# Gates and output projections of a decoder layer: three reduced-precision passes replaced by one plain f32 pass, weights prefetched into freed page buffers

## The chip, the cores and the metric

The program runs on one core of one Trainium2 chip. A core has five engines that run side by side and wait for each other through semaphores: TensorE (PE, matrix products; its weight loads are shown as PEld), VectorE (DVE), ScalarE (ACT), GpSimd (POOL) and SyncE (SP), which here issues nearly all DMAs. The metric is the device time of one execution in microseconds; it is the median of several runs.

## The reference

One decoder layer over 1024 prompt tokens and 8 x 4 sample tokens, 1056 tokens of 1024 features, in float32. What matters here is the line that joins the attention branch and the gated branch, and what feeds and follows it:

```
h = x * (1.0 + sc1) + sh1
q, k, v, logf, u, gv, ga, gg = _mixer_inputs(h, w_in, b_f, gln_g, gln_b)
a = fox_fn(q, k, v, logf)
gm = gmlp_fn(u, gv)
m = (jax.nn.sigmoid(ga) * (a @ w_ao) + jax.nn.sigmoid(gg) * (gm @ w_go)) @ w_o
x = _layernorm(ALPHA * x + (1.0 + g1) * m, ln1_g, ln1_b)
```

`ga` and `gg` are two products of `h` (1024 features) with 1024 columns of `w_in` each; `w_ao` and `w_go` are 512 x 1024, `w_o` is 1024 x 1024. Behind it come a router and a mixture of experts.

## The kernel before

The program is a row of stages, each a block with its own code on each engine and a barrier at its end: modulation, input projections, gated branch, prompt attention, sample attention (`attend_sample`), the stage of this change (`mix`), the output product with its layer norm and router logits (`mixer_out`), then routing, experts and the final combine. Features lie on the 128 partitions: `g.hT` (8 chunks of 128 features), `g.aT` and `g.uT` (4 chunks each) stand side by side in `g.arena`, 1056 columns a chunk, one per token.

`attend_sample` goes through 8 sequences of 32 cache pages, half a sequence a unit. SP loads 16 key pages into `k_pg` and 16 value pages into `v_pg` (128 partitions x 16 x 512 floats each) for every unit, and waits before each load until the pages there have been used: keys until TensorE has transposed them (`t_full`), values until TensorE has multiplied with them (`pv_done`). Behind the last unit comes a chain of small steps on TensorE, VectorE and ScalarE that joins the parts; its last instruction, the copy in L1382, writes the sample columns of `g.aT`.

`mix` computes the gates, their sigmoids and the sum into `mT`. The tokens are cut into 3 column blocks of 352 (`BLK`). The outer loop runs over column blocks `j`, the inner one over the 8 row blocks `n` of 128 output features. For each of the 24 steps TensorE makes 24 products of a 128 x 128 weight with 128 x 352 values: 8 for each of two gates and 4 for each of two output projections. Each product is three matmuls on operands of type float32r, since weights and values are split into a rounded part `hi` and the rest `lo`:

```
for k, (w, v) in enumerate(((w_hi, x_hi), (w_hi, x_lo), (w_lo, x_hi))):
    last = nc.tensor.matmul(out, w[p][:, at], v[:, x, :], ...
```

The split is made inside the stage. SP loads the weights of a step in three pieces into `w_raw` (L1482, L1485), anew for each column block; ScalarE rounds each piece to `w_hi` (L1530, the first in L1538), VectorE subtracts to get `w_lo` (L1545). At the start of every column block ScalarE rounds the values to `x_hi` (L1461), and VectorE and GpSimd make `x_lo` (L1467). After the products ScalarE takes the sigmoids (L1534), VectorE multiplies (L1556) and GpSimd adds into `mT` (L1571). The results take four PSUM banks a step, in two sets `b`; TensorE waits for `used[b]` before it writes a set again. Ahead of the stage `m.start(...)` sets semaphores to 1 on GpSimd and runs a barrier.

`mixer_out` multiplies `mT` with `w_o` (L1677): per tile of 128 tokens two halves of 8 matmuls of 128 x 512. SP issues at its start, in this order, `w_o` in two halves (L1641), eight modulation rows (L1645, L1647), the norm's parameters (L1651), router weights (L1653, L1657) and the tokens' tiles of `x` (L1662). TensorE makes both halves of tiles 0 and 1 and then waits for GpSimd's `h2` of tile 0 (L1816), which comes from VectorE's chain over tile 0 (L1763 on the rows, then L1781 to L1601).

Of the kernel before, what the change touches and what calls it, by code (L numbers as in the profile page):

```python
# [895 lines left out]
def attend_sample(nc, io, g, ps):  # L896
# [13 lines left out]
    with ExitStack() as ctx:  # L910
# [9 lines left out]
        k_pg, v_pg = m.sb("k_pg", [P, KS, DA]), m.sb("v_pg", [P, UP, DA])  # L920
# [18 lines left out]
        q_new, k_new, v_new = (m.sb(n, [NS, DA]) for n in ("q_new", "k_new", "v_new"))  # L939
        new_in = m.sem("new_in")  # L940
        parts_m, parts_l = m.sb("parts_m", [DEC_B, 9, R]), m.sb("parts_l", [DEC_B, 9, R])
        parts_w = m.sb("parts_w", [DEC_B, 9, R])
# [35 lines left out]
        with nc.Block() as block:  # L978
            @block.sync
            def _(sp):  # L980
                sp.dma_start(table_in_order[:], io["page_table"].rearrange("b n -> (b n)").rearrange("(a n) -> a n", a=1))\
                    .then_inc(table_in, 16)
                sp.dma_start(q_new[:], g.q_rows).then_inc(new_in, 16)
                for dst, src in ((k_new, io["new_k_sample"]), (v_new, io["new_v_sample"])):
                    sp.dma_start(dst[:], src[0].rearrange("b s h d -> (b s) (h d)")).then_inc(new_in, 16)
# [35 lines left out]
                for first in (0, 2):  # L1021
                    values(DEC_B - 1, 1, first)

# [82 lines left out]
            def _(pe):  # L1106
# [123 lines left out]
                flat = parts_w[:].rearrange("b n r -> b (n r)")  # L1230
# [27 lines left out]
            def _(dve):  # L1258
# [89 lines left out]
                parts = "b (n r) -> b n r"  # L1348
                link(nc.vector.tensor_copy(parts_m[:], ps[0:DEC_B, 1, 0:9 * R].rearrange(parts, r=R)))
                link(nc.vector.tensor_copy(parts_l[:], ps[0:DEC_B, 2, 0:9 * R].rearrange(parts, r=R)))  # L1350

                link(nc.vector.tensor_reduce(top[:], parts_m[:].rearrange("b n r -> b r n"), AX.X, ALU.min))
                nc.vector.tensor_tensor(parts_m[:], top[:].unsqueeze(1).to_broadcast([DEC_B, 9, R]), parts_m[:],
                                        ALU.subtract).then_inc(shifted, 1)
                dve.wait_ge(c_act, 2)
                link(nc.vector.tensor_tensor(parts_l[:], parts_l[:], parts_w[:], ALU.mult))
                link(nc.vector.tensor_reduce(total[:], parts_l[:].rearrange("b n r -> b r n"), AX.X, ALU.add))
                link(nc.vector.reciprocal(total[:], total[:]))
                nc.vector.tensor_tensor(parts_w[:], parts_w[:], total[:].unsqueeze(1).to_broadcast([DEC_B, 9, R]),
# [26 lines left out]
            def _(act):  # L1386
# [22 lines left out]
                nc.scalar.activation(parts_w[:], parts_m[:], ACT.Exp).then_inc(c_act, 1)  # L1409


def mix(nc, io, g, ps, mT):

    KA = DA // P
    LH = KD * P  # L1420
    PIECES, QUARTERS, QC = 3, 4, 4
    F32R = mybir.dt.float32r
    STEPS = KD // 2
    with ExitStack() as ctx:
        m = Mem(nc, ctx, "mix")
        w_raw = [m.sb(f"w_raw{p}", [P, LH]) for p in range(PIECES)]
        w_hi, w_lo = ([m.sb(f"w_{n}{p}", [P, LH], F32R) for p in range(PIECES)] for n in ("hi", "lo"))

        x_hi, x_lo = (m.sb(f"x_{n}", [P, QUARTERS * QC, BLK], F32R) for n in ("hi", "lo"))
        sg = [m.sb(f"sg{i}", [P, 2, BLK]) for i in range(2)]  # L1430
        raw_in, hi_done, lo_done, w_used = (m.sems(n, PIECES) for n in ("raw_in", "hi_done", "lo_done", "w_used"))
        x_hi_done, x_lo_done = m.sems("x_hi_done", QUARTERS), m.sems("x_lo_done", QUARTERS)

        gated, used, added = (m.sems(n, 2) for n in ("gated", "used", "added"))

        seen = m.sems("seen", QUARTERS)
        sp_seen, pool_seen = m.sem("sp_seen"), m.sem("pool_seen")
        gate_v = io["w_in"][0].rearrange("(k p) n -> p k n", p=P)
        out_v = [w[0].rearrange("(k p) n -> p k n", p=P) for w in (io["w_attn_out"], io["w_gmlp_out"])]
        mT_flat = mT[:].rearrange("p k n -> p (k n)")  # L1440

        m.start(lo_done + w_used + used + added)

        def steps(eng, block_start, body):

            with eng.Fori(0, 3) as j:
                block_start(j)
                with eng.Fori(0, STEPS) as pair:
                    for b in range(2):
                        body(j, pair, b, KD * j + 2 * pair + b)  # L1450

        def quarter(q, j):

            src, first = ((g.hT, 0), (g.hT, QC), (g.aT, 0), (g.uT, 0))[q]
            return src[:, first:first + QC, bass.ds(j * BLK, BLK)]

        def split_hi(eng, copy, q, j):

            eng.wait_ge(w_used[1 if q < 2 else 2], START + KD * j)
            eng.sem_inc(seen[q], 1)  # L1460
            copy(x_hi[:, q * QC:(q + 1) * QC, :], quarter(q, j)).then_inc(x_hi_done[q], 1)  # L1461

        def split_lo(eng, tensor_tensor, q, j):
            at = slice(q * QC, (q + 1) * QC)
            eng.wait_ge(x_hi_done[q], j + 1)
            eng.sem_inc(seen[q], 1)
            tensor_tensor(x_lo[:, at, :], quarter(q, j), x_hi[:, at, :].bitcast(F32), ALU.subtract)\  # L1467
                .then_inc(x_lo_done[q], 1)

        with nc.Block() as block:  # L1470
            @block.sync
            def _(sp):
                def body(j, pair, b, n):
                    column = (2 * pair + b) * P
                    for p in range(PIECES):

                        sp.wait_ge(lo_done[p], START + n)

                        sp.sem_inc(sp_seen, 1)
                        raw = w_raw[p][:].rearrange("p (k n) -> p k n", n=P)  # L1480
                        if p < 2:
                            sp.dma_start(raw, gate_v[:, :, bass.ds(column + (COL_GA, COL_GG)[p], P)]).then_inc(raw_in[p], 32)  # L1482
                            continue
                        for o in range(2):
                            sp.dma_start(raw[:, o * KA:(o + 1) * KA, :], out_v[o][:, :, bass.ds(column, P)])\  # L1485
                                .then_inc(raw_in[p], 16)

                steps(sp, lambda j: None, body)

                sp.wait_ge(lo_done[0], START + 3 * KD)  # L1490
                sp.dma_start(w_raw[0][:].rearrange("p (k n) -> p k n", n=P), gate_v[:, :, COL_GA:COL_GA + P])\
                    .then_inc(raw_in[0], 32)

            @block.tensor
            def _(pe):
                def product(j, out, p, w_chunks, x_first):

                    for i, c in enumerate(w_chunks):
                        at, x = slice(c * P, (c + 1) * P), x_first + i
                        if x % QC == 0:  # L1500
                            pe.wait_ge(x_lo_done[x // QC], j + 1)
                        for k, (w, v) in enumerate(((w_hi, x_hi), (w_hi, x_lo), (w_lo, x_hi))):
                            last = nc.tensor.matmul(out, w[p][:, at], v[:, x, :], start=(i == 0 and k == 0),  # L1503
                                                    stop=(i == len(w_chunks) - 1 and k == 2))
                    return last

                def body(j, pair, b, n):
                    pe.wait_ge(used[b], START + STEPS * j + pair)
                    for p in range(2):
# [3 lines left out]
                    for o in range(2):  # L1513
                        last = product(j, ps[:, 4 * b + 2 + o, 0:BLK], 2, range(o * KA, (o + 1) * KA), KD + o * KA)
# [898 lines left out]
```

## Time and profile before

| what | before |
|---|---|
| median of 3 runs | 2108.95 us (2108.65 to 2120.86) |
| span of the profiled execution | 2103.6 us |
| TensorE busy | 1718.4 us, 82% |
| VectorE busy | 732.0 us, 35% |
| ScalarE busy | 431.1 us, 20% |
| GpSimd busy | 285.6 us, 14% |
| mean granted TensorE clock | 0.888 |
| `mix`: first to last matmul | 1055.30 to 1344.09 us |
| `mixer_out`: first SP issue, first matmul | 1347.58, 1355.65 us |

The span is measured from the first to the last instruction of one profiled execution; the runs' times hold something around it, 5.35 us by the median. Matmuls are pipelined: the duration shown for one is longer than the distance from one to the next, so rates are taken from start times and counts. The granted clock is a share of 2.4 GHz: 1.00 is the upper level, 0.50 the lower one of 1.2 GHz.

### The profile page before, as it was taken

The page shows a single profiled execution, that of the slowest core. Times are in us where ns is not written, and L with a number is a line of the kernel's source. Part 1 is how long each engine was busy: PE and PEld are TensorE (multiplying, and loading weights), DVE is VectorE, ACT ScalarE, POOL GpSimd, SP SyncE. Part 2 cuts the span into 40 slices and gives each one's busy share as a digit, 9 for nine tenths or more (in the row PEclk, how much of TensorE's full clock was granted, in tenths as well). Part 3 has the DMA queues.
Part 4 walks back from the last instruction along what each step waited for, and adds up shares of the span by engine and source line. Part 5 has one row for each costly group of instructions (what it writes and reads, how often), then busy time and mean ns, then how long its engine had stood idle before and what let it go on. Part 6 is the DMA issues. An engine that isn't in the chain of part 4 may idle for free. (4 is left out here: it accounts for less than half of the span.)

```text
span 2103.6 us, 30608 instructions
## 1 busy us (share of the span) xinstructions
PE 1718.4 (82%) x11079; PEld 1064.3 (51%) x11079; DVE 732.0 (35%) x1167; ACT 431.1 (20%) x755; POOL 285.6 (14%) x392
## 2 busy tenths in 40 slices
PE   5999998789886988888599999799448898789920
PEld 3444446444444656555399999644224343344410
DVE  2110119344553433343354554254421111111138
ACT  1000011244432222222043343101101111011113
POOL 0000010100002111110032231022300000000034
PEclk8999999777777999999699999999769989899965
DMA  8323420000005999999354545521059878879944
GB/s 309 116 101 103 162 85 3 1 1 0 0 0 172 385 387 387 387 387 387 109 141 120 143 115 134 191 87 70 26 199 313 280 255 283 290 258 325 306 156 155
DMA packets 276134, 385.44 MB, mean 183 GB/s; under 512 B 18220, under 2 KB 175549, under 8 KB 276054
## 3 DMA queue, kind: packets, MB, share of 16 engines
q1 hardware_dynamic: 262904, 336.85, 47.7%
q0 software_dynamic: 8560, 30.97, 4.3%
q10 hardware_dynamic: 4608, 16.78, 2.0%
q8 instruction: 41, 0.67, 0.1%
q14 instruction: 21, 0.17, 0.0%
HBM read 354.48 MB, written 30.07 MB: 183 GB/s over the span
## 5 line engine op out<-in xcount | busy, mean ns | idle before, releaser
L2097 PE MATMUL ps<-we_w_gu,ex_xT 128*128 128x512 f32 x512 | 256.2, 659 | 57.0 <-DMA we_w_gu<-w_exp_up 55.4
L326 PE MATMUL ps<-w_w,g_arena 128*128 128x512 f32 x512 | 228.4, 605 | 7.6 <-issue 4.0
L2097 PEld LDWEIGHTS ps<-we_w_gu,ex_xT 128*128 128x128 f32 x512 | 106.8, 212 | 202.9 <-issue 200.6
L1503 PE MATMUL ps<-mix_x_hi,mix_w_hi 128*128 128x352 f32 x576 | 188.7, 328 | 18.5 <-DVE mix_x_lo L1467 16.8
L1503 PE MATMUL ps<-mix_x_hi,mix_w_lo 128*128 128x352 f32 x576 | 186.9, 324 | 0.0
L1503 PE MATMUL ps<-mix_x_lo,mix_w_hi 128*128 128x352 f32 x576 | 186.5, 324 | 0.0
L1133 PE MATMUL ps<-g_ident,sat_k_pg 128*128 128x128 f32 x1024 | 129.0, 280 | 42.7 <-DMA sat_k_pg<-cache_k 38.7
L326 PEld LDWEIGHTS ps<-w_w,g_arena 128*128 128x128 f32 x512 | 97.6, 193 | 127.2 <-issue 125.9
L1133 PEld LDWEIGHTS ps<-g_ident,sat_k_pg 128*128 128x128 f32 x1024 | 113.9, 144 | 75.6 <-issue 70.1
L1545 DVE TENSOR_TENSOR mix_w_lo<-mix_w_raw,mix_w_hi 128x1024 fp32r<-128x1024 f32 x73 | 125.9, 1756 | 32.9 <-ACT mix_w_hi L1530 25.0
L1102 ACT COPY sat_kT<-ps 128x512 f32<-128x512 f32 x128 | 73.5, 587 | 249.7 <-PE ps L1133 249.7
L1677 PE MATMUL ps<-mo_w_o,m_mT 128*128 128x512 f32 x256 | 114.6, 603 | 11.2 <-DMA mo_w_o<-w_o 11.2
L1503 PEld LDWEIGHTS ps<-mix_x_hi,mix_w_hi 128*128 128x128 f32 x576 | 109.5, 190 | 20.6 <-DVE mix_x_lo L1467 17.6
L741 PE MATMUL ps<-pat_qkT 66*128 66x512 f32 (+3 forms) x192 | 110.7, 714 | 9.8 <-ACT pat_pr L868 6.4
L1102 DVE COPY sat_kT<-ps 128x512 f32<-128x512 f32 x128 | 87.7, 690 | 86.2 <-PE ps L1133 82.0
L2116 PE MATMUL ps<-we_w_dn,ex_aT 128*128 128x512 f32 x256 | 116.4, 597 | 1.4 <-DVE ex_aT L2159 1.4
L2159 DVE COPY ex_aT<-ps 128x256 f32<-128x256 f32 x32 | 13.6, 425 | 284.0 <-PE ps L2105 284.0
L1503 PEld LDWEIGHTS ps<-mix_x_lo,mix_w_hi 128*128 128x128 f32 x576 | 110.3, 191 | 0.0
L1503 PEld LDWEIGHTS ps<-mix_x_hi,mix_w_lo 128*128 128x128 f32 x576 | 109.4, 190 | 0.0
L1530 ACT CAST mix_w_hi<-mix_w_raw 128x1024 fp32r<-128x1024 f32 x72 | 75.0, 1046 | 113.3 <-PE ps L1503 113.3
L1677 PEld LDWEIGHTS ps<-mo_w_o,m_mT 128*128 128x128 f32 x256 | 48.4, 193 | 67.9 <-issue 56.3
L2184 ACT ACTIVATE ex_gate<-ps 128x256 f32<-128x256 f32 x32 | 12.3, 386 | 292.0 <-PE ps L2097 292.0
(371 smaller groups left out, 2140.7 us busy)
## 6 DMA issues: line engine op xcount, KB each, us to landing
sat_k_pg<-cache_k SPq DMA_DIRECT2D x256, 256.0 KB, 7.9
sat_v_pg<-cache_v SPq DMA_DIRECT2D x256, 256.0 KB, 7.9
we_w_gu<-w_exp_gate SPq DMA_DIRECT2D x32, 1024.0 KB
we_w_gu<-w_exp_up SPq DMA_DIRECT2D x32, 1024.0 KB
we_w_dn<-w_exp_down SPq DMA_DIRECT2D x32, 1024.0 KB, 8.3
mix_w_raw<-w_in SPq DMA_DIRECT2D x49, 512.0 KB
g_arena<-w_ada SPq DMA_DIRECT2D x16, 1024.0 KB
y_rows<-ex_y ACTq DMA_DIRECT2D x32, 512.0 KB, 6.8
```

The lines of the kernel that those rows point to most:

```text
L326: last = nc.tensor.matmul(ps[:, b, :], g.hT[:, k, t * P:(t + 1) * P], w[s][:, k, :], start=(k == 0), stop=(k == KD - 1))
L741: last = nc.tensor.matmul(ps[:, 2 * (u % 2) + at // 512, 0:n], qkT[:, hh, 0, i * P:(i + 1) * P], qkT[:, hh, 1, at:at + n], start=True, sto ...
L1102: copy(kT[:, pp % 2, :, j * P:(j + 1) * P], ps[:, j, :].rearrange("p (c k) -> p c k", c=KC))\
L1133: last = nc.tensor.transpose(ps[:, j, c * P:(c + 1) * P], k_pg[:, 4 * pp + j, c * P:(c + 1) * P], g.ident[:])
L1503: last = nc.tensor.matmul(out, w[p][:, at], v[:, x, :], start=(i == 0 and k == 0), stop=(i == len(w_chunks) - 1 and k == 2))
L1530: nc.scalar.copy(w_hi[p][:], w_raw[p][:]).then_inc(hi_done[p], 1)
L1545: nc.vector.tensor_tensor(w_lo[p][:], w_raw[p][:], w_hi[p][:].bitcast(F32), ALU.subtract)\
L1677: last = nc.tensor.matmul(ps[:, 2 * b + half, :], mT[:, k, t * P:(t + 1) * P], w_o[:, k, half * 512:(half + 1) * 512], start=(k == 0), sto ...
L2097: last = nc.tensor.matmul(ps[:, 2 + s, :], xT[s][:, k, :], w_gu[s][:, k, :], start=(k == 0), stop=(k == KD - 1))
L2116: last = nc.tensor.matmul(ps[:, 6 + half, :], aT[s][:, k, :], w_dn[s][:, k, half * 512:(half + 1) * 512], start=(k == 0), stop=(k == KE - 1))
L2159: copy(aT[s][:], ps[:, 4 + s, 0:KE * P].rearrange("p (k n) -> p k n", k=KE)).then_inc(aT_copied[s], 1)
L2184: nc.scalar.activation(gate[s][:], ps[:, 2 + s, 0:DE], ACT.Silu).then_inc(gated[s], 1)
```

## The change

In `mix` the split goes away: each product is one matmul on plain f32 weights and values, straight from `g.hT`, `g.aT` and `g.uT`. The loops are written out (no loop instructions), with the row blocks `n` outside and the column blocks `j` inside, so that the weights of a row block are loaded from memory once and serve three steps. There are two sets of weight buffers; SP refills a set when the third step of its row block is done. The semaphores start at 0, and `m.start` with its barrier is gone.

The weight buffers are no own tensors. `k_pg` and `v_pg` are now allocated outside `attend_sample` and stay until the end of `mixer_out`. The key pages' room holds both weight sets, and later `mixer_out`'s `x`, `r`, `h`, `ln_b` and `hT`; the value pages' room holds `w_o`. At the end of its work in `attend_sample` SP waits until the last keys are transposed and issues the first two weight sets, then waits until the last values are used and issues `w_o`. To make room, `q_new` and `k_new` of `attend_sample` lie in a part of `kT` and the `parts` tiles in `lf_now`. The outer allocation has semaphores of its own and so a release with a barrier behind `mixer_out`.

```diff
@@ attend_sample, SP
                 for first in (0, 2):
                     values(DEC_B - 1, 1, first)
+
+                for pp in range(4):
+                    for e in range(2):
+                        sp.wait_ge(t_full[e][pp], START + 2 * UNITS)
+                for n in range(2):
+                    load_mix_weights(sp, io, g, n)
+                for pp in range(4):
+                    sp.wait_ge(pv_done[pp], START + UNITS)
+                sp.dma_start(g.w_o, io["w_o"][0].rearrange("(k p) n -> p k n", p=P)).then_inc(g.w_o_in, 16)
@@ mix
-        m.start(lo_done + w_used + used + added)
...
             def _(sp):
...
+                for n in range(SETS, KD):
+                    s = n % SETS
+                    last = BLOCKS * (n - SETS) + BLOCKS - 1
+
+                    sp.wait_ge(values_full[last % 2], last // 2 + 1)
+                    load_mix_weights(sp, io, g, n)
...
             def _(pe):
...
+                for n in range(KD):
+                    s = n % SETS
+                    for j in range(BLOCKS):
+                        step = BLOCKS * n + j
+                        b, at = step % 2, slice(j * BLK, (j + 1) * BLK)
+                        pe.wait_ge(used[b], step // 2)
+                        for p in range(2):
+                            if j == 0:
+                                pe.wait_ge(g.mix_in[s][p], 16 * (n // SETS) + 16)
+                            for k in range(KD):
+                                last = nc.tensor.matmul(ps[:, 4 * b + p, 0:BLK], g.mix_w[s][p][:, k, :], g.hT[:, k, at],
+                                                        start=(k == 0), stop=(k == KD - 1))
+                        last.then_inc(gates_full[b], 1)
+                        if j == 0:
+                            pe.wait_ge(g.mix_in[s][2], 32 * (n // SETS) + 32)
+                        for o, x in enumerate((g.aT, g.uT)):
+                            for k in range(KA):
+                                last = nc.tensor.matmul(ps[:, 4 * b + 2 + o, 0:BLK], g.mix_w[s][2][:, o * KA + k, :],
+                                                        x[:, k, at], start=(k == 0), stop=(k == KA - 1))
+                        last.then_inc(values_full[b], 1)
@@ mixer_out
-                for half in range(2):
-                    at = slice(half * 512, (half + 1) * 512)
-                    sp.dma_start(w_o[:, :, at], io["w_o"][0].rearrange("(k p) n -> p k n", p=P)[:, :, at])\
-                        .then_inc(w_in[half], 16)
-
...
-                pe.wait_ge(w_in[0], 16)
+                pe.wait_ge(g.w_o_in, 16)
                 product(0, 0)
-                pe.wait_ge(w_in[1], 16)
                 product(0, 1)
@@ new
+def load_mix_weights(sp, io, g, n):
...
+    s, KA, column = n % 2, DA // P, n * P
+    gate_v = io["w_in"][0].rearrange("(k p) n -> p k n", p=P)
+    for p, at in enumerate((COL_GA, COL_GG)):
+        sp.dma_start(g.mix_w[s][p], gate_v[:, :, at + column:at + column + P]).then_inc(g.mix_in[s][p], 16)
+    for o, w in enumerate((io["w_attn_out"], io["w_gmlp_out"])):
+        sp.dma_start(g.mix_w[s][2][:, o * KA:(o + 1) * KA, :],
+                     w[0].rearrange("(k p) n -> p k n", p=P)[:, :, column:column + P]).then_inc(g.mix_in[s][2], 16)
```

ScalarE keeps in `mix` only the sigmoid, VectorE only the multiplication, GpSimd only the addition, each 24 times as before.

Three places in the order of instructions. First SP, from the last value page of `attend_sample` into `mix` and `mixer_out`, in the kernel before (`sat_v_pg` are the value pages, `mix_w_raw` a step's weights, `mo_w_o` is `w_o`, `g_arena` takes the modulation rows):

```order
L996 DMA sat_v_pg<-cache_v 128x512
L978 UNCONDITIONAL_BRANCH
L1471 UNCONDITIONAL_BRANCH
...
L1482 DMA mix_w_raw<-w_in 128x8x128
...
L1637 UNCONDITIONAL_BRANCH
L1641 DMA mo_w_o<-w_o 128x8x512 x2
L1645 DMA g_arena<-ada_rows 128x1024
L1647 DMA g_arena<-ada_rows 32x1x1024
```

And the same place of the changed kernel (`pg_k_pg` and `pg_v_pg` are the key and value pages' rooms):

```order
L997 DMA pg_v_pg<-cache_v 128x512
L2242 DMA pg_k_pg<-w_in 128x8x128 x2
L2244 DMA pg_k_pg<-w_attn_out 128x4x128
L2244 DMA pg_k_pg<-w_gmlp_out 128x4x128
...
L1032 DMA pg_v_pg<-w_o 128x8x1024
L979 UNCONDITIONAL_BRANCH
L1435 UNCONDITIONAL_BRANCH
...
L1555 UNCONDITIONAL_BRANCH
L1558 DMA g_arena<-ada_rows 128x1024
L1560 DMA g_arena<-ada_rows 32x1x1024
```

The first weights and `w_o` moved from behind the branches into the next block to ahead of them, directly behind the last value page; `mixer_out`'s queue begins with the modulation rows. Next TensorE at the entry of `mix`, before: the stage's loop heads and the first two products of a step, three matmuls each.

```order
L1253 MATMUL ps<-g_ident,sat_o_new 64x32
L978 UNCONDITIONAL_BRANCH
L1494 UNCONDITIONAL_BRANCH
...
L1503 MATMUL ps<-mix_x_hi,mix_w_hi 128x352
L1503 MATMUL ps<-mix_x_lo,mix_w_hi 128x352
L1503 MATMUL ps<-mix_x_hi,mix_w_lo 128x352
```

And TensorE in the changed kernel from the end of `attend_sample`, the first step of `mix` (16 matmuls for the gates, 8 for the projections), and from the last step into `mixer_out`:

```order
L1263 MATMUL ps<-g_ident,sat_o_new 64x32
L979 UNCONDITIONAL_BRANCH
L1444 UNCONDITIONAL_BRANCH
L1456 MATMUL ps<-g_arena,pg_k_pg 128x352 x16
L1463 MATMUL ps<-g_arena,pg_k_pg 128x352 x8
...
L1434 UNCONDITIONAL_BRANCH
L1582 UNCONDITIONAL_BRANCH
L1590 MATMUL ps<-pg_v_pg,m_mT 128x512 x32
L1609 MATMUL ps<-g_ident,pg_k_pg 128x128 x8
```

A product went from three matmuls on split operands to one on the arena and the weights as loaded; the pair of rows stands 24 times, without loop instructions.

## Rows read from the trace of the kernel before

**Rows 1.** The page's part 1: busy us, share and instructions of each engine.
```profile
PE 1718.4 (82%) x11079; PEld 1064.3 (51%) x11079; DVE 732.0 (35%) x1167; ACT 431.1 (20%) x755; POOL 285.6 (14%) x392
```

**Rows 2.** Busy time by stretch; columns as named in the first row.
```profile
core 0: us, PE busy (x) PEld busy (x) DVE busy (x) ACT busy (x) POOL busy (x), PEclk, DMA share, GB/s
1055.30:1344.40 289.10, 282.26 (x1728) 280.05 (x1728) 146.53 (x97) 102.98 (x106) 71.96 (x32) 0.98 0.48 127
1344.40:1355.60 11.20, 0.01 (x1) 0.00 (x0) 0.89 (x1) 1.28 (x1) 1.46 (x4) 0.72 0.62 216
314.50:352.40 37.90, 37.90 (x131) 24.40 (x129) 36.79 (x47) 9.25 (x13) 6.14 (x1) 1.00 0.02 4
```

**Rows 3.** Timeline, into `mix`: start us, us, engine, line, operation, [idle before <-releaser].
```profile
1043.66 0.58 DVE L1382 COPY g_arena<-ps 64x128 f32<-64x128 f32 x2 [5.42 <-PE ps L1253]
1046.39 1.28 ACT L1536 ACT_TABLE_LOAD   x1 [20.30 <-PEq L89]
1046.98 1.11 SPq L1482 DMA_DIRECT2D mix_w_raw<-w_in  x2
1055.30 0.66 PE L1503 MATMUL ps<-mix_x_hi,mix_w_hi 128*128 128x352 f32 x1 [11.68 <-DVE mix_x_lo L1467]
...
1344.09 0.32 PE L1503 MATMUL ps<-mix_x_hi,mix_w_lo 128*128 128x352 f32 x1
```

**Rows 4.** Timeline of TensorE in the gated branch: plain f32 products of 352 columns.
```profile
314.57 38.03 PE L504 MATMUL ps<-g_arena,u_w_u 128*128 128x352 f32 x128
352.44 0.72 PE L513 MATMUL ps<-gm_wsT,z_z 128*128 128x128 f32 x5
```

**Rows 5.** Timeline, from `mix` through the first tile of `mixer_out`.
```profile
1345.75 0.93 POOL L1571 TENSOR_TENSOR m_mT<-mix_sg 128x352 f32 x1 [9.84 <-DVE mix_sg L1556]
1347.58 1.01 SPq L1641 DMA_DIRECT2D mo_w_o<-w_o  x2
...
1355.65 29.66 PE L1677 MATMUL ps<-mo_w_o,m_mT 128*128 128x512 f32 x64 [11.24 <-DMA mo_w_o<-w_o]
1385.40 1.09 PE L1696 MATMUL ps<-g_ident,mo_h 128*128 128x128 f32 x8
1386.33 7.03 PE L1677 MATMUL ps<-mo_w_o,m_mT 128*128 128x512 f32 x16
1393.30 0.64 PE L1708 MATMUL ps<-mo_hT,mo_w_r 128*32 128x128 f32 x16
```

**Rows 6.** Timeline of VectorE, start of `mixer_out`.
```profile
1368.57 2.49 DVE L1763 TENSOR_SCALAR g_arena<-g_arena 128x1024 f32<-128x1024 f32 x4 [23.16 <-DMA g_g<-ada_rows]
...
1372.58 1.23 DVE L1781 TENSOR_TENSOR mo_r<-ps,g_arena 128x1024 f32<-128x1024 f32 x1
1374.34 1.23 DVE L1791 SCALAR_TENSOR_TENSOR mo_r<-mo_x,mo_r 128x1024 f32<-128x1024 f32 x1 [0.54 <-DMA mo_x<-x_prompt]
```

**Rows 7.** Groups of instructions in 1044 to 1348 us: busy us, mean ns | idle before.
```profile
L1571 POOL TENSOR_TENSOR m_mT<-mix_sg 128x352 f32 x24 | 38.5, 1605 | 218.5 <-DVE mix_sg L1556 218.5
...
L1556 DVE TENSOR_TENSOR mix_sg<-ps,mix_sg 128x704 f32<-128x704 f32 x24 | 21.4, 892 | 117.7 <-PE ps L1503 117.7
L1534 ACT ACTIVATE mix_sg<-ps 128x704 f32<-128x704 f32 x24 | 18.2, 759 | 68.4 <-PE ps L1503 68.4
```

**Rows 8.** Timeline of SP's queue, last value pages of `attend_sample`.
```profile
1000.07 7.64 SPq L996 DMA_DIRECT2D sat_v_pg<-cache_v  x13
```

**Rows 9.** Timeline of TensorE, last keys and last values of `attend_sample`.
```profile
999.11 1.97 PE L1133 MATMUL ps<-g_ident,sat_k_pg 128*128 128x128 f32 x16
...
1013.12 1.07 PE L1178 MATMUL ps<-sat_v_pg,sat_prT 128*32 128x512 f32 x8 [0.34 <-DMA sat_v_pg<-cache_v]
```

**Rows 10.** Busy time by stretch, first matmuls of `mixer_out` and the rest of its first tiles.
```profile
1355.60:1359.00 3.40, 3.35 (x4) 1.51 (x5) 0.00 (x0) 0.00 (x0) 0.00 (x0) 0.50 1.04 387
1359.00:1385.00 26.00, 26.00 (x61) 11.36 (x59) 10.76 (x15) 0.29 (x1) 4.34 (x2) 0.99 0.58 203
```

More of the change, by code:

```diff
@@ L1452, in quarter @@
[L1452 to L1468, printed above, removed]
@@ L1494, in _ @@
             @block.tensor
             def _(pe):
[L1496 to L1505, printed above, removed]
@@ L1507, in body @@
-                def body(j, pair, b, n):
-                    pe.wait_ge(used[b], START + STEPS * j + pair)
-                    for p in range(2):
-                        pe.wait_ge(lo_done[p], START + n + 1)
-                        product(j, ps[:, 4 * b + p, 0:BLK], p, range(KD), 0).then_inc(w_used[p], 1)
-                    pe.wait_ge(lo_done[2], START + n + 1)
-                    for o in range(2):
-                        last = product(j, ps[:, 4 * b + 2 + o, 0:BLK], 2, range(o * KA, (o + 1) * KA), KD + o * KA)
-                    last.then_inc(w_used[2], 1)
@@ L1534, in body @@
+                for step in range(STEPS):
+                    b = step % 2
+                    act.wait_ge(gates_full[b], step // 2 + 1)
+                    act.wait_ge(added[b], step // 2)
                     nc.scalar.activation(sg[b][:], ps[:, 4 * b:4 * b + 2, 0:BLK], ACT.Sigmoid).then_inc(gated[b], 1)
-                nc.scalar.preload_act_table(ACT.Sigmoid)
-                act.wait_ge(raw_in[0], 32)
-                nc.scalar.copy(w_hi[0][:], w_raw[0][:]).then_inc(hi_done[0], 1)
-                steps(act, block_start, body)
@@ L1574, in _ @@
-                steps(pool, block_start, body)
+                for step in range(STEPS):
+                    b, n, j = step % 2, step // BLOCKS, step % BLOCKS
+                    pool.wait_ge(used[b], step // 2 + 1)
+                    nc.gpsimd.tensor_tensor(mT[:, n, j * BLK:(j + 1) * BLK], sg[b][:, 0, :], sg[b][:, 1, :], ALU.add)\
+                        .then_inc(added[b], 1)
 class Norm:
@@ L2374, in hybrid_decoder_step @@
         g2 = m.sb("g2", [P, 2, D])
-        with ExitStack() as m_ctx:
-            mT = Mem(nc, m_ctx, "m").sb("mT", [P, KD, T])
-            mix(nc, io, g, ps, mT)
-            g.x1 = g.arena[:, 0:NT * D].rearrange("p (t n) -> p t n", t=NT)
-            at = NT * D
-            g.rows = {"g2": (g2[:, 0, :], g2[:, 1, :])}
-            for name in ("g1", "sc2", "sh2"):
-                g.rows[name] = (g.arena[:, at:at + D], g.arena[:, at + D:at + 2 * D])
-                at += 2 * D
-            g.ln_g = g.arena[:, at:at + D]
-            mixer_out(nc, io, g, ps, mT)
+        with ExitStack() as pg_ctx:
+            pg_mem = Mem(nc, pg_ctx, "pg")
+            g.k_pg, g.v_pg = pg_mem.sb("k_pg", [P, 16, DA]), pg_mem.sb("v_pg", [P, 16, DA])
+            keys, values = (pages[:].rearrange("p a n -> p (a n)") for pages in (g.k_pg, g.v_pg))
+            g.mix_w = [[keys[:, (3 * s + i) * KD * P:(3 * s + i + 1) * KD * P].rearrange("p (k n) -> p k n", k=KD)
+                        for i in range(3)] for s in range(2)]
+            g.mix_in = [pg_mem.sems(f"mix_in{s}", 3) for s in range(2)]
+            g.w_o, g.w_o_in = values.rearrange("p (k n) -> p k n", k=KD), pg_mem.sem("w_o_in")
+            attend_sample(nc, io, g, ps)
+            with ExitStack() as m_ctx:
+                mT = Mem(nc, m_ctx, "m").sb("mT", [P, KD, T])
+                mix(nc, io, g, ps, mT)
+                g.x1 = g.arena[:, 0:NT * D].rearrange("p (t n) -> p t n", t=NT)
+                at = NT * D
+                g.rows = {"g2": (g2[:, 0, :], g2[:, 1, :])}
+                for name in ("g1", "sc2", "sh2"):
+                    g.rows[name] = (g.arena[:, at:at + D], g.arena[:, at + D:at + 2 * D])
+                    at += 2 * D
+                g.ln_g = g.arena[:, at:at + D]
+                mixer_out(nc, io, g, ps, mT, keys)
         with ExitStack() as w_ctx:
```

125 lines of the change are left out of this document (32 added, 93 removed).

## The prediction

> **What bounds the kernel now.** I read the page's engine shares first: TensorE is busy 82% of the span and no other engine over 35% [rows 1]. A share is an average over stages, so the second view is the busy time by stretch: from the first to the last matmul of `mix` TensorE is busy 282 of 289 us at a granted clock of 0.98, its upper level, while DMA stands at 0.48 [rows 2]. Inside `mix` TensorE sets the pace, not the splits on VectorE and ScalarE, and not the weights. The third view, the timeline, shows what no share shows: at both seams of the stage nothing computes. The last copy of `attend_sample` ends at 1044.24 (1043.66 + 0.58), and the first matmul waits until 1055.30 for weights that SP issues only at 1046.98 and that then have to be split [rows 3]. GpSimd's last addition ends at 1346.68, SP issues `w_o` at 1347.58, and the first matmul on it starts at 1355.65 after a wait of 11.24 us [rows 5].
>
> **The matmuls.** Before: first start 1055.30, last start 1344.09 [rows 3], and about 0.16 more until the next could have started: 289.0 us for 24 x 24 = 576 products, 0.502 us each with the stalls at the column blocks.
>
> After: 576 plain f32 matmuls of 128 x 128 with 128 x 352. This very form stands in the trace: the 128 matmuls of L504 take from 314.57 to 352.44, that is 37.87 / 128 = 0.296 us each [rows 4], at granted clock 1.00 [rows 2]. 576 x 0.296 = 170.4 us. That stretch had nearly no DMA beside it (0.02), which is the lower bound. For the upper one I take L1677, f32 with 512 columns beside DMA: 16 in 1386.33 to 1393.30, 0.436 us each [rows 5]; scaled by 352/512 this is 0.2995, or 172.5 us. I take 170.4, since the form is the same.
>
> To this comes the rise of the clock. TensorE has waited when `mix` starts. In `mixer_out`, which also starts after a wait, the first 3.4 us run at 0.50 [rows 10], and the first 64 matmuls take 29.75 us (1355.65 to 1385.40) instead of 64 x 0.436 = 27.9 [rows 5]. I add that 1.9 us; at best 0, at worst double. So 172.3 after, 289.0 before: **-116.7** (bounds -118.6 to -112.7).
>
> The rule of the Trainium skill that speaks against this change is in "FP8 and Floating Point Precision", section "TensorE Precision Notes": a true FP32 product takes four passes through the array. By that, four passes would take the place of three: 4/3 of 289 us, 385 us in place of 172, and about 2188 for the whole. This trace does not agree: L504 takes 0.296 us a product [rows 4], three passes with their stalls 0.502. The measured rate goes into the sum.
>
> Nothing else in `mix` can hold TensorE at that rate. A step is 24 x 0.296 = 7.1 us. What is left beside it for each step is 0.76 us of sigmoid, 0.89 us of multiplication and 1.6 us of addition [rows 7], 3.25 us in a row, and a PSUM set comes back only after another whole step. A weight set is 12 x 128 KB = 1.57 MB; the old stage moved 127 GB/s on the average [rows 2], and at that rate a set takes 12.4 us. It has 21.3 us, the three steps of the other set. Without this cover each of the six refills would cost what it exceeds 21.3 us.
>
> **The entry.** Before: 1044.24 to 1055.30, 11.1 us. After: the weights are in place, and what is left is the block's end. Its price without `m.start` is in the trace at the end of `mix`: 1346.68 to 1347.58, 0.9 us [rows 5]. With `m.start` it is 1044.24 to ScalarE's table load at 1046.39, 2.15 us [rows 3], the upper bound. I take 1.3, the first with some 0.4 us for the first weight load and the longer list of semaphores to clear. **-9.8** (bounds -10.2 to -8.9). That needs the first set, 3.1 MB for two, by 1045.5. SP issues its last value page at 1007.7 [rows 8]; the keys are all transposed by 1001.1 [rows 9], so the new wait on them is over when SP gets there. From 1007.7 there are 38 us; at 127 GB/s two sets take 25 us.
>
> The wait on the last values ends near 1014.2 (1013.12 + 1.07, [rows 9]), `w_o` goes then and has until about 1221. Behind SP's two new waits stands nothing but the block's end, some 30 us later. What the new transfers can harm is the last value pages, for which TensorE already waits 0.34 us [rows 9]. They share one queue, and the pages are ahead in it: I take 0. If transfers issued from 1007.7 on took half the bandwidth until the pages land, near 1013, it would cost up to 5 us, which goes into the range.
>
> **The exit into `mixer_out`.** The drain (VectorE, GpSimd, block's end) stays. Before: TensorE starts 8.07 us after SP's first issue and has made tiles 0 and 1 after 37.82 us (1385.40 - 1347.58). After: `w_o` has long been there; it starts at about 0.2 and is done at 0.2 + 29.75 = 29.95: **-7.9**, if `h2` of tile 0 is there by then. In the old trace it came at 1385.35 or so, just in time, so VectorE's chain must come earlier too. It starts when the modulation rows are in, 20.99 us after SP's first issue (1368.57). They stand behind `w_o`'s 4.19 MB in the queue; at the 387 GB/s beside TensorE's first matmuls [rows 10] these are 10.8 us, so 10.2 after. With 4.0 us for the steps on the rows (1368.57 to 1372.58, [rows 6]) VectorE is ready at 14.2 and then waits for tile 0, done at 0.2 + 1.9 + 13.9 = 16.0. From there to TensorE's transposes it was 12.8 us (1372.58 to 1385.40): 28.8, before 29.95. The tile of `x` (1374.34, so 26.8 before, 16.0 after) is needed at 17.4. So the whole 7.9 counts, by a margin of 1.2 us. The lower bound is no gain at all; the upper -9.8, if the clock is still up after a wait that shrinks from 11 to about 4 us.
>
> **The rest.** The new release behind `mixer_out` is one more block's end, **+0.9** (0 to 2.15). The removed splits, most of VectorE's 147 us and ScalarE's 103 us in the old stretch [rows 2], lay beside TensorE and are worth nothing but the entry and the stalls counted above. The shared tiles in `kT` and `lf_now` are written when their old content is used up and move no instruction on the path.
>
> **Sum.** 2103.6 - 116.7 - 9.8 - 7.9 + 0.9 = 1970.1 us of span. The median of the runs, 2108.95, is 5.35 above the span; with that, **1975.5 us**.
>
> **The rivals.**
>
> *The exit gives nothing.* `h2` of tile 0 comes as late as before, because rows, router weights or `x` do not move up by 10.8 us (SP's issues may be slow of their own), so TensorE stands before the transposes. For it: the margin of 1.2 us. Against it: the work in the queue shrinks by its first 4.19 MB. Time 1975.5 + 7.9 = 1983.4.
>
> *A new stall in every step.* The bank's return or the written-out stream costs TensorE something at each of the 24 steps, as the 0.9 us that a block's end costs: 24 x 0.9 = 22, 1997. Against it: a whole step of slack, and L504 runs written out at 0.296 with such waits in it.
>
> *The clock falls, slower than before.* If f32 at full rate were granted only the lower level, each matmul would take 0.592 us: 340.8 in place of 170.4, so 2144. Gain and loss meet when 133.4 / 170.4, that is 78% of the stream, runs at the lower level. Against it: 1.00 over the 38 us of L504 [rows 2] and 0.99 over the 26 us of L1677 [rows 10].
>
> *Each f32 product costs a third more than the three matmuls it replaces, slower than before.* 0.502 x 4/3 = 0.669 us, times 576 is 385 us in place of 172, so about 2188. Against it: L504's 0.296 us. This is the rule of the Trainium skill, "FP8 and Floating Point Precision", section "TensorE Precision Notes".
>
> *That the change does nothing* would need TensorE not to be the bound of `mix`; 282 busy of 289 us exclude it.
>
> **How the numbers follow.** Likeliest, 77%: the sum, 1975.5, with its own range from 1971 (clock never down, twice) to 1985 (upper prices of the matmuls, of the entry and of the value pages). The exit gives nothing 12%, a stall in every step 5%, the clock 2%, a third more 1%, more gain than the sum allows 3%. To leave out no more than 2 in 10 the range goes from 1969 to 1987, which holds the first two cases. A measurement of this kernel can tell about 1%, 21 us, from no change. Faster by more: all but the two slower cases and 1% for a larger stall, 0.96; the same 0.01; slower 0.03.
>
> **What would show it.** In the changed profile: matmuls of `mix` 0.296 us apart at clock 0.98 or more; the first 1.3 us after the last copy of `attend_sample`; no wait of TensorE on a weight DMA; the last about 172 us later; the first matmul of `mixer_out` under 1 us after SP's first issue there; the transposes of tile 0 some 30 us after it. A spacing of 0.4 us or more, a wait on DMA at the row blocks, or a granted clock near 0.5 in the stage would make the prediction wrong.

## The result: slower, 1.019 of before, and the profile after

| what | before | after |
|---|---|---|
| median of four runs each | 2109.86 us (2108.65 to 2120.86) | 2148.74 us (2147.27 to 2151.38) |
| ratio of the times | | 1.0187, 95% interval 1.0157 to 1.0216 |
| span of the profiled execution | 2103.6 us | 2149.4 us |
| `mix`: first to last matmul start | 288.8 us | 343.1 us (1047.66 to 1390.8) |
| last copy of `attend_sample` to first matmul of `mix` | 11.06 us | 1.31 us |
| `mixer_out`: SP's first issue to the transposes of tile 0 | 37.82 us | 30.19 us |

The median before has one run more than the three above. Forecast were 1975.5 us; the time is 173 us above it, and the sign is wrong. Both seams became as short as forecast. What did not come is the shorter stream of matmuls: it grew by 54 us.

Page of after, part 1, and its busy time by stretch (columns as named in its first row); they answer to [rows 1, 2]:

```profile
PE 1779.3 (83%) x10503; PEld 1005.3 (47%) x10503; DVE 603.2 (28%) x1091; ACT 341.6 (16%) x670; POOL 234.4 (11%) x383
```

```profile
core 0: us, PE busy (x) PEld busy (x) DVE busy (x) ACT busy (x) POOL busy (x), PEclk, DMA share, GB/s
1047.60:1391.20 343.60, 343.54 (x1152) 220.18 (x1152) 20.52 (x23) 19.33 (x25) 21.42 (x23) 0.99 0.11 28
```

In `mix` TensorE is busy 343.54 of 343.60 us, at a granted clock of 0.99, with DMA at 0.11. So nothing stalls it, and the clock is at its upper level: the matmuls themselves take this time. And there are 1152 of them in the row, for the 576 products that the code writes.

Timeline of after into `mix` (start us, us, engine, line, operation, [idle before <-releaser]); it answers to [rows 3]:

```profile
1045.77 0.58 DVE L1392 COPY g_arena<-ps 64x128 f32<-64x128 f32 x2 [5.42 <-PE ps L1263]
1047.48 1.28 ACT L1469 ACT_TABLE_LOAD   x1 [19.30 <-PEq L95]
1047.66 12.27 PE L1456 MATMUL ps<-g_arena,pg_k_pg 128*128 128x352 f32 x32 [1.93 <-PEq L95]
...
1059.77 4.90 PE L1463 MATMUL ps<-g_arena,pg_k_pg 128*128 128x352 f32 x16
...
1064.51 0.76 PE L1456 MATMUL ps<-g_arena,pg_k_pg 128*128 128x352 f32 x2
```

The copy ends at 1046.35, the first matmul starts 1.31 us later. The 16 matmuls of L1463 take 1064.51 - 1059.77 = 4.74 us, 0.2963 each: the spacing that L504 had [rows 4]. But the code of L1463 has 2 projections of 4 products in a step, 8 products, where the row says x16, and L1456 has 2 gates of 8, 16, where the row says x32.

Timeline of after, from the end of `mix` through the first tile of `mixer_out`; it answers to [rows 5, 6]:

```profile
1391.38 0.89 DVE L1483 TENSOR_TENSOR mix_sg<-ps,mix_sg 128x704 f32<-128x704 f32 x1 [13.31 <-PE ps L1463]
1392.35 0.92 POOL L1491 TENSOR_TENSOR m_mT<-mix_sg 128x352 f32<-128x352 f32 x1 [13.27 <-DVE mix_sg L1483]
1394.04 0.34 SPq L1558 DMA_DIRECT2D g_arena<-ada_rows  x1
...
1394.08 29.40 PE L1590 MATMUL ps<-pg_v_pg,m_mT 128*128 128x512 f32 x64 [2.81 <-PEq L95]
...
1407.45 2.49 DVE L1675 TENSOR_SCALAR g_arena<-g_arena 128x1024 f32<-128x1024 f32 x4 [15.18 <-DMA g_g<-ada_rows]
...
1411.46 1.23 DVE L1693 TENSOR_TENSOR pg_k_pg<-ps,g_arena 128x1024 f32<-128x1024 f32 x1
...
1424.23 1.09 PE L1609 MATMUL ps<-g_ident,pg_k_pg 128*128 128x128 f32 x8 [0.74 <-POOL pg_k_pg L1728]
```

TensorE starts 0.04 us after SP's first issue and goes through its 29.40 us; then it waits 0.74 us for `h2` of tile 0. VectorE begins 13.4 us after SP's first issue (20.99 before) and turns to the product of tile 0 (L1693) 17.4 us after it.

**Where the 45.8 us of the span are.** From the end of the last copy to the transposes of tile 0 it was 1385.40 - 1044.24 = 341.2 us before and is 1424.23 - 1046.35 = 377.9 after: 36.7 of them. Ahead of that stretch are 2.1, behind it 7.0, and 6.1 of these in the experts, whose code the change does not touch (below). The runs' ratio, 39 us, is near the 36.7.

### The profile page after: what moved, and what is told of

Same layout as the page of the kernel before. It is cut to its first block and busy times, and to the rows that moved or that the text cites. A ratio compares the mean times of both kernels' runs of the same rounds, so it can differ in the third digit from the quotient of the medians.

```text
span 2149.4 us, 28405 instructions
## 1 busy us (share of the span) xinstructions
PE 1779.3 (83%) x10503; PEld 1005.3 (47%) x10503; DVE 603.2 (28%) x1091; ACT 341.6 (16%) x670; POOL 234.4 (11%) x383
## 5 line engine op out<-in xcount | busy, mean ns | idle before, releaser
L1456 PE MATMUL ps<-g_arena,pg_k_pg 128*128 128x352 f32 x768 | 233.8, 463 | 1.9 <-PEq L95 1.9
L1456 PEld LDWEIGHTS ps<-g_arena,pg_k_pg 128*128 128x128 f32 x768 | 147.2, 192 | 84.3 <-DMA z_z<-w_ada 2.0
L1143 PE MATMUL ps<-g_ident,pg_k_pg 128*128 128x128 f32 x1024 | 129.1, 281 | 41.6 <-DMA pg_k_pg<-cache_k 37.7
L1143 PEld LDWEIGHTS ps<-g_ident,pg_k_pg 128*128 128x128 f32 x1024 | 113.8, 143 | 74.5 <-issue 68.9
L1463 PE MATMUL ps<-g_arena,pg_k_pg 128*128 128x352 f32 x384 | 117.5, 459 | 0.0
L1590 PE MATMUL ps<-pg_v_pg,m_mT 128*128 128x512 f32 x256 | 114.3, 602 | 2.8 <-PEq L95 2.8
L1483 DVE TENSOR_TENSOR mix_sg<-ps,mix_sg 128x704 f32<-128x704 f32 x24 | 21.4, 892 | 324.5 <-PE ps L1463 324.5
L1463 PEld LDWEIGHTS ps<-g_arena,pg_k_pg 128*128 128x128 f32 x384 | 73.0, 190 | 40.6
L1590 PEld LDWEIGHTS ps<-pg_v_pg,m_mT 128*128 128x128 f32 x256 | 48.2, 192 | 59.7 <-issue 59.7
L728 PE MATMUL ps<-g_ident,pat_pr 128*128 128x128 f32 x288 | 57.9, 344 | 15.9 <-ACT pat_prT L812 13.8
L1166 PE MATMUL ps<-sat_kT,sat_q_now 128*32 128x128 f32 x2048 | 68.8, 275 | 0.0
L2028 PEld LDWEIGHTS ps<-we_w_dn,ex_aT 128*128 128x128 f32 x256 | 46.1, 190 | 48.4 <-issue 45.9
```

Source lines behind the costliest of these rows:

```text
L728: last = nc.tensor.transpose(ps[:, 4 + b, i * P:(i + 1) * P], pr[u % NPB][:, (kb + i) * P:(kb + i + 1) * P], g.ident[:])
L1143: last = nc.tensor.transpose(ps[:, j, c * P:(c + 1) * P], k_pg[:, 4 * pp + j, c * P:(c + 1) * P], g.ident[:])
L1166: last = nc.tensor.matmul(ps[at, 4 + half, pp * P:(pp + 1) * P], q_now[:, half, c, :], kT[:, pp % 2, c, j * P:(j + 1) * P], start=False, s ...
L1456: last = nc.tensor.matmul(ps[:, 4 * b + p, 0:BLK], g.mix_w[s][p][:, k, :], g.hT[:, k, at], start=(k == 0), stop=(k == KD - 1))
L1463: last = nc.tensor.matmul(ps[:, 4 * b + 2 + o, 0:BLK], g.mix_w[s][2][:, o * KA + k, :], x[:, k, at], start=(k == 0), stop=(k == KA - 1))
L1590: last = nc.tensor.matmul(ps[:, 2 * b + half, :], mT[:, k, t * P:(t + 1) * P], w_o[:, k, half * 512:(half + 1) * 512], start=(k == 0), sto ...
```

## The experiments

**The theory after the result (A).** A plain f32 product of this form is two TensorE instructions in the trace, 0.2963 us each, so 0.593 a product; the three float32r matmuls are one instruction each, 3 x 0.161 = 0.483 (18 of them took 2.90 us, 1060.05 to 1062.95, in the trace of before). The counts of groups that the change does not touch say the same (view of a line's instructions: duration in ns as min/median/max, first and last start). Before, L504's code has 3 x 4 x 8 = 96 products; L1503's has 576 of each kind of pair:

```profile
L504 PE MATMUL ps<-g_arena,u_w_u x192: 459/459/462, 314.6 to 382.7; 128*128 128x352 f32 x192
```

```profile
L1503 PE MATMUL ps<-mix_x_hi,mix_w_hi x576: 320/323/662, 1055.3 to 1343.8; 128*128 128x352 f32 x192
```

Rivals: the new frame (B), the clock (C), the early loads (D).

### e1: plain products in the old frame

```diff
-for k, (w, v) in enumerate(((w_hi, x_hi), (w_hi, x_lo), (w_lo, x_hi))):
-    last = nc.tensor.matmul(out, w[p][:, at], v[:, x, :], ...
+last = nc.tensor.matmul(out, w_hi[p][:, at].bitcast(F32), x_hi[:, x, :].bitcast(F32), ...
```

> The kernel before with one edit: in mix the three matmuls of a product (f32r pieces hi x hi, hi x lo, lo x hi) become one plain f32 matmul on the hi pieces, so the two lo terms are left out of the result; loads, splits, waits, block order and both seams stay. Theory A (a plain f32 product costs two TensorE instructions of 0.296 us, 0.592 in all, against 3 x 0.161 = 0.483 for the three): mix from first to last matmul 576 x 0.592 = 341 us, 352 if the 10.8 us of stalls at the column blocks stay, against 289.0; the whole 2161 to 2172 us, slower by 2.4 to 3%. Rival B (a product is one instruction of 0.296 us and the new frame, its weights, waits or code, is what cost the time): 170 to 190 us of mix, about 2000 us for the whole. Rival C (the clock): the granted clock of the stretch would be near 0.5; A wants it at 0.98 or more.

Measured: 2172.95 us, ratio 1.0313 (1.0264 to 1.0361) to the kernel before on the same chip (median 2104.02).

```profile
L1502 PE MATMUL ps<-mix_x_hi,mix_w_hi x1152: 459/459/956, 1055.6 to 1407.7; 128*128 128x352 f32 x192
```

```profile
core 0: us, PE busy (x) PEld busy (x) DVE busy (x) ACT busy (x) POOL busy (x), PEclk, DMA share, GB/s
1055.60:1407.90 352.30, 345.84 (x1152) 220.75 (x1152) 145.21 (x97) 102.65 (x106) 71.13 (x32) 0.99 0.40 104
```

The 576 products of the code are 1152 instructions, and `mix` takes 352 us with the stalls left in: A's number, on old loops, old loads and old waits, at clock 0.99. B and C fall.

### e6: two float32r matmuls a product

```diff
-for k, (w, v) in enumerate(((w_hi, x_hi), (w_hi, x_lo), (w_lo, x_hi))):
+for k, (w, v) in enumerate(((w_hi, x_hi), (w_hi, x_lo))):
```

> The kernel before with two f32r matmuls a product in place of three (the lo x hi term is left out of the result; its split is still made). Theory A (an f32r matmul of this size costs 0.161 us whatever stands beside it): mix 1152 x 0.161 = 185.5 us, 196 with the stalls at the blocks, 93 us off the whole: about 2016 us. Rival E (what spaces the three is not the matmuls but the splits or the weights of the step): 250 us or more of mix, 2070 or more.

Measured: 2031.32 us, ratio 0.9657 (0.9605 to 0.9708), 15 us above A's forecast. From first to last matmul it is 206.7 us, 11 more than A said. The matmuls of the second kind and the busy time of the stretch (columns as above), then the waits for GpSimd's part of `x_lo` (us in total, times, longest), first before, then e6:

```profile
L1503 PE MATMUL ps<-mix_x_lo,mix_w_hi x576: 317/322/498, 1060.5 to 1266.7; 128*128 128x352 f32 x192
```

```profile
1060.00:1266.90 206.90, 193.83 (x1152) 190.71 (x1152) 144.46 (x97) 105.05 (x106) 71.69 (x32) 0.95 0.67 177
```

```profile
PE ps L1503 <- POOL mix_x_lo L1467: 1.7, 4, 0.5
```

```profile
PE ps L1503 <- POOL mix_x_lo L1467: 7.8, 6, 2.4
```

One instruction a matmul again, and taking away 576 of 1728 took 82 us: 0.161 each would be 93. Of the difference some 6 us are waits: TensorE idles 206.90 - 193.83 = 13.1 us inside the stretch in place of 289.10 - 282.26 = 6.8 [rows 2], since it now comes to the second to fourth quarter of a block's `x_lo` sooner than GpSimd makes them. The other 4 lie in the matmuls, 193.83 / 1152 = 0.168 us each in place of 282.26 / 1728 = 0.163, at a granted clock of 0.95 in place of 0.98. E falls: the time follows the number of float32r matmuls, and the splits are near the path once there are two of them.

### e5: the early loads taken out of the changed kernel

```diff
 (end of attend_sample, SP)
-for n in range(2):
-    load_mix_weights(sp, io, g, n)
...
-sp.dma_start(g.w_o, ...)
 (start of mix, SP)
+for n in range(SETS):
+    load_mix_weights(sp, io, g, n)
 (start of mixer_out, SP)
+sp.dma_start(g.w_o, ...)
```

> The changed kernel without its early loads: the first two weight sets are issued when mix begins, w_o when mixer_out begins, as before the change; the matmuls stay plain f32. Theory A (the matmuls alone made the change slower, and the two early loads did bring about what I took for them): the entry grows from 1.3 us to the wait for the first weight piece, some 6 us, and the exit gives its 7.6 us back; about 12 us over the changed kernel, 2156 to 2164. Rival D (the early loads bring nothing, since they cost elsewhere what they save, at the last value pages for one): within 3 us of the changed kernel, 2146 to 2152.

Measured: 2154.22 us, ratio to before 1.0248 (1.0203 to 1.0293), where the changed kernel had 1.0187 (1.0157 to 1.0216): about 13 us more by the ratios, though their intervals overlap. The medians differ by 5.5 us only, and 2154.22 lies between the forecasts of A and D. The trace decides:

```profile
1047.70 0.58 DVE L1384 COPY g_arena<-ps 64x128 f32<-64x128 f32 x2 [5.42 <-PE ps L1255]
...
1049.40 1.03 SPq L2237 DMA_DIRECT2D pg_k_pg<-w_in  x2
...
1053.73 11.13 PE L1450 MATMUL ps<-g_arena,pg_k_pg 128*128 128x352 f32 x32 [6.07 <-DMA pg_k_pg<-w_in]
...
1399.15 0.37 SPq L1551 DMA_DIRECT2D pg_v_pg<-w_o  x1
...
1412.19 29.12 PE L1585 MATMUL ps<-pg_v_pg,m_mT 128*128 128x512 f32 x64 [16.00 <-DMA pg_v_pg<-w_o]
...
1441.15 1.04 PE L1604 MATMUL ps<-g_ident,pg_k_pg 128*128 128x128 f32 x8
```

The entry is 1053.73 - 1048.28 = 5.45 us in place of 1.31, the exit 42.0 in place of 30.19: the early loads are worth 4.1 and 11.8 us in the changed kernel. (Against before they are worth 7.6 at the exit, since before loaded `w_o` in two halves and could start on the first.) The rest of the shorter entry, 11.06 - 5.45 = 5.6 us, is what else stood ahead of the first matmul before. The line that shows it is ScalarE's first rounding, in the trace of before:

```profile
1051.07 1.04 ACT L1538 CAST mix_w_hi<-mix_w_raw 128x1024 fp32r<-128x1024 f32 x1 [3.40 <-DMA mix_w_raw<-w_in]
```

From there to the first matmul at 1055.30 the splits took 4.2 us. The stage also began later: SP's first issue came 2.74 us after the copy [rows 3], in e5 1.12 (1049.40 - 1048.28), without `m.start` and its barrier; no run takes `m.start` away alone. (The load itself took 0.2 us longer in e5.)

D falls: both seams grew, and the stage ahead did not end sooner without the early loads (its last copy at 1048.28, in the changed kernel at 1046.35). In this run the same experts took 439.8 us, in the changed kernel's trace 453.2, which is why the two times lie so near each other.

### e9 and e11: the early loads with the old products

```diff
 (end of attend_sample, SP)
+sp.dma_start(g.w_raw0[:]..., io["w_in"]...).then_inc(g.raw_in0, 32)
 (mix, SP, second column block)
+sp.dma_start(g.w_o[:, n % KD, :], w_o_v[:, n % KD, 0:512]).then_inc(g.w_o_in, 16)
```

Beside these loads e9 moves the same small tiles as the change, writes out SP's loop over the weights and exchanges the places of two modulation rows.

> The kernel before with its three f32r matmuls a product, and of the change only what moves loads: the first weight piece of mix is loaded at the end of the attention on samples, the first half of w_o in the second column block of mix (there is room for half of it), the second half stays first in the queue of mixer_out. Theory A (the products were the loss, the early loads a gain): exit 5 to 8 us shorter (the rows come 5.4 us earlier in the queue in place of 10.8), entry 2 to 4 us shorter, one or two more releases of 0.9: 2098 to 2104 us, 0.997 of the kernel before. Rival D (early loads bring nothing): 2107 to 2113.

Measured: 2089.58 us, ratio 0.9926 (0.990 to 0.9953): more than forecast, and not from there. Of its 15 us the trace shows 3.4 at the entry and 3.6 at the exit (34.2 us from SP's first issue, since the rows still stand behind 2 MB of `w_o`, and VectorE's chain over tile 0 now comes last), with 2.6 lost in `mix`. But the page loads of `attend_sample`, which keep the DMA engines busy through the middle of that stage (share 1.05), were all issued 13 us sooner. The stretch 800 to 960 us, first before, then e9:

```profile
800.00:960.00 160.00, 139.78 (x2002) 95.17 (x1999) 62.30 (x88) 39.19 (x74) 19.11 (x77) 1.00 1.05 387
```

```profile
800.00:960.00 160.00, 145.87 (x2084) 99.46 (x2080) 65.59 (x93) 40.86 (x78) 21.78 (x88) 1.00 1.05 406
```

387 GB/s became 406. No instruction of these loads differs; what differs for them is the place of the two page buffers in SBUF, the on-chip memory. e11 puts 32 unused bytes ahead of them:

```diff
+m.sb("pad", [P, 8])
 k_pg, v_pg = m.sb("k_pg", [P, KS, DA]), m.sb("v_pg", [P, UP, DA])
```

> e9 with the same 32 bytes ahead of its page buffers, which puts them back to 32 bytes past a multiple of 64. Theory F: 387 GB/s, 356 us of page loads, so 13 us over e9; what is left against the kernel before is then what the early loads bring by e9's trace (entry 3.4 us shorter, exit 3.6, mix 2.6 longer): 0.997 to 0.999 of before. Rival G: 406 GB/s and 0.992 as e9.

Measured: 2105.61 us, 0.9994 (0.9968 to 1.0019), at 387 GB/s. So the early loads with the old products are worth nothing that these runs can tell from no change (the interval reaches 7 us down and 4 up; the 4.4 us that e9's trace shows would lie within it), and e9's gain goes with the place of the pages.

### e10, e14, e15: only the place of the page buffers

The kernel before with one unused tile of 32, 160 and 416 bytes ahead of `k_pg`, as in e11's diff with 8, 40 and 104 floats; the buffers then begin 128 past a multiple of 256, on a multiple of 512, and 256 past one.

> The kernel before with one unused tile of 32 bytes a partition ahead of the page buffers of attend_sample: both buffers then begin at a multiple of 64 bytes in SBUF, in place of 32 bytes past one; no instruction changes. Why: in e9 the page loads ran at 406 GB/s over the middle of their stage, in before, after, e1, e5 and e6 at 387, and of what e9 edited near them it was the place of the two buffers that changed (in the five others they lie 32 bytes past a multiple of 64). Theory F (the place sets the rate): 406 GB/s, the page loads 343 us from first to last issue in place of 356, 13 us off the whole, 0.994 of before. Rival G (e9's rate came from the chip of that hour or from other edits): 387 GB/s, 1.000.

> The kernel before with an unused tile of 160 bytes a partition ahead of the page buffers of attend_sample, so that both begin at a multiple of 512 bytes in SBUF, as in e9 and e13; no instruction changes. Multiples of 64 alone changed nothing (e10: 128 past a multiple of 256, 387 GB/s), and 32 bytes past e9's place took e9's rate away (e11). Theory F2 (a place on 512 bytes, or on 256, sets the rate): 406 GB/s, page loads 343 us in place of 356, 0.994 of before. Rival H (something of e9's edits other than the place): 387 GB/s, 1.000.

> As e14 with 416 bytes in place of 160: the page buffers begin 256 bytes past a multiple of 512. If a multiple of 256 is enough: 406 GB/s and 0.994 of before. If it takes 512: 387 GB/s and 1.000.

| | place | GB/s, 800 to 960 us | page loads, first to last issue | ratio to before |
|---|---|---|---|---|
| before | 352 past a multiple of 512 | 387 | 357.0 us | |
| e10 | 128 past a multiple of 256 | 387 | 355.6 us | 1.0008 (0.9984 to 1.0032) |
| e14 | multiple of 512 | 406 | 344.5 us | 0.9922 (0.9895 to 0.9950) |
| e15 | 256 past a multiple of 512 | 406 | 342.3 us | 0.9929 (0.9900 to 0.9958) |

My first form of it, multiples of 64, fell with e10. Both places on a multiple of 256 gave 406 GB/s; 96 and 128 past one gave 387, and so did 32 (e11) and 224 (the changed kernel and e5). The places between were not tried.

### e13, e16, e17: the experts' weights and the rest

e16 is the kernel before with e14's tile and 32 bytes ahead of the experts' weight buffers; e13 is e9 with those 32 bytes; e17 puts every tile of 2 KB or more on a multiple of 256.

```diff
+we = Mem(nc, w_ctx, "we")
+we.sb("pad", [P, 8])
-weights = ExpertWeights(nc, io, g, Mem(nc, w_ctx, "we"))
+weights = ExpertWeights(nc, io, g, we)
```

> e9 with 32 unused bytes ahead of the experts' weight buffers too, which puts these at a multiple of 64 bytes as well (in e9 and before they lie 32 past one). In that stage TensorE waits 55 to 63 us for w_exp_up, so it is bound by these loads. Theory F, if it holds for these loads too: experts from first to last matmul 435 us or less in place of 440 to 454, 10 us or more under e9, 0.987 of before. If it holds for the pages alone: as e9, 0.992.

> The kernel before with two unused tiles and nothing else: the 160 bytes of e14, and 32 bytes ahead of the experts' weight buffers, which puts those at a multiple of 512 bytes too, as in e13. Theory F2: 13 us off the page loads and some 15 off the experts (432 us from first to last matmul in e13, 440 to 455 in the kernels with the old place): about 2078 us, 0.987 of before, and within 8 us of e13, whose early loads brought next to nothing in e11. Rival H: 1.000.

> The kernel before, with unused bytes ahead of every tile of 2 KB or more a partition so that each begins at a multiple of 256 bytes in SBUF; no instruction changes. e14 and e15 showed 406 GB/s in place of 387 for the page buffers at multiples of 512 and of 256, e16 a faster stage of the experts for their weight buffers. Theory F2 for all loads: page loads 343 us, experts some 432 us as in e16, and a little more from the other loads (first weights, the weights of mix, the tiles of mixer_out and of the last stage), most of which are hidden: 2062 to 2071 us, 0.979 to 0.983 of before. If only those two stages wait for loads: as e16, 0.982. Rival (some tile at 256 is worse, for the engines' reads for one): 0.985 or more.

Measured: e13 2075.14 us, 0.9843 (0.9814 to 0.9872); e16 2071.39 us, 0.9823 (0.9794 to 0.9851); e17 2072.84 us, 0.9843 (0.9802 to 0.9885). The experts' matmuls, before and in e16:

```profile
L2097 PE MATMUL ps<-we_w_gu,ex_xT x512: 592/592/1217, 1558.5 to 2005.6; 128*128 128x512 f32 x171
```

```profile
L2098 PE MATMUL ps<-we_w_gu,ex_xT x512: 592/592/1217, 1545.3 to 1977.4; 128*128 128x512 f32 x171
```

432 us in place of 447. In the ten traces with these buffers at their old place, 224 bytes past a multiple of 256, the stage took 439.6 to 454.6 us, in e13 and e16 432.1, in e17 426.8. The 6.1 us between the traces of before and after lie within the scatter of the ten. The intervals of e13 and e9, and of e16 and e14, which differ by this one tile, do not overlap. e13 and e16, forecast at 0.987, gained a little more than that. e17 shows no gain beyond e16: its median lies above its forecast, and its interval holds all three of its theories. e16, two unused tiles and no other edit, beats both kernels.

## Why the prediction was wrong, step by step

- **The matmuls: wrong, and 171 of the 173 us.** This is the step that failed, the price of a plain product. "37.87 / 128 = 0.296 us each" [rows 4] is right for the 128 instructions of the row. The next line, "576 x 0.296", counted the products of the code. One product is two instructions: the term should have been 1152 x 0.296 = 341.0 us and the ramp of 1.9, against 289.0, so +53.9 in place of -116.7 (measured +54.3). With it the sum is 2103.6 + 53.9 - 9.8 - 7.9 + 0.9 = 2140.7 us of span, 8.7 below the measured one; the 2.1 ahead of the stretch and the 6.1 in the experts are nearly all of that. [Rows 5] held the count that contradicts it: the 64 matmuls of L1677 ahead of the transposes are, in the code, two tiles of two halves of 8, that is 32. The upper bound, from L1677, had the same fault, so both ends of the range were off by the same factor, and L504 seemed to be confirmed by it. The sign that the prediction named, matmuls 0.296 us apart at clock 0.98 or more, came true all the same, since a trace counts instructions; only the 172 us of the stage could tell.
- **The rule I set aside.** The fourth rival had the mechanism, a plain product that costs more than the three matmuls, at 1%. The Trainium skill, "FP8 and Floating Point Precision", section "TensorE Precision Notes", says that true FP32 takes four passes through the array. No trace shows passes; what the traces show is 0.593 us a plain product, 3.7 times the 0.161 of a float32r matmul, which would fit four passes if a float32r matmul is one. I wrote that the trace does not agree, and compared one half of a product with a whole one. The rival's own price, 0.669 us and 2188, was too high: 0.593 is 1.23 times the 0.483 of the three matmuls, not 4/3 of their 0.502 with the stalls.
- **The clock rival: the time fits, the mechanism does not.** It gave 2144, 5 below the median, from 0.592 us a matmul at the lower level. The granted clock was 0.99; the same 0.592 came from two instructions at the upper one.
- **The ramp** of 1.9 us: 2.6 (32 matmuls in 12.11 us where 32 x 0.2963 are 9.48).
- **Nothing else holds TensorE in `mix`**: right, 343.54 busy of 343.60 us; no wait on a weight DMA.
- **The entry**, 1.3 us: right, 1.31, though no run prices its 0.4 us for the weight load and the semaphores apart. e5 splits the gain: 4.1 the early load, 5.6 the missing splits and the earlier start of the stage.
- **The exit**, 29.95 us and a margin of 1.2: 30.19, near it, but not as said, and in part by luck. The modulation rows were to come 10.8 us sooner, the time of `w_o` in the queue; they came 7.6 sooner. So VectorE began on tile 0 at 17.4 us, not at 16.0, and with the same 12.8 us behind that its chain came last: TensorE waited 0.74 for `h2`, and the margin was gone. The rival "exit gives nothing" did not come.
- **The extra release**, +0.9: from the transposes to the experts' first matmul 173.7 in place of 173.1 us, +0.6. No run takes the release away alone.
- **The 5.35 us from span to median**: in the four runs after, each time stands 1.8 to 2.0 us above its own span (2151.38 against 2149.4). The other 3.4 or so were the distance of one profiled execution from the median.

## What to carry to other kernels

Before a row's rate is multiplied by a count from the code, count the same group in both: if the trace has twice the instructions that the code has matmuls, the row's rate is that of half a product. An upper and a lower bound that come from rows of the same kind share such a fault, so a second price must come from a different one, here the busy time of a whole stage over the products that its code writes. Where a stage waits for loads, print where its buffers begin before anything else is moved.

## What the runs showed of the hardware

- A plain f32 matmul of 128 x 128 with 128 x 352 stands in the trace as two instructions 0.296 us apart, each with its weight load; a float32r matmul of that size as one, 0.161 us. So three float32r matmuls (0.483) beat one f32 (0.593), as long as the splits lie beside them.
- Page loads into buffers that begin on a multiple of 256 bytes ran at 406 GB/s, into others (32, 96, 128 and 224 bytes past one) at 387. The Trainium skill, "DMA: Bandwidth & Descriptors", section "How a descriptor splits into AXI transactions", says, by the vendor's account, that a descriptor is split into transactions of 256 bytes and that one which reads must start on a 256-byte boundary, so that a descriptor that starts off one can need a transaction more. An estimate from that for the 2 KB that a page gives each partition is 9 in place of 8, an eighth more. The runs show 5%, and here the buffers are the side that is written, of which the page says nothing. So the runs show the effect of the place; its mechanism stays open.
